# Norms 1 and 2 of a decoder layer, moved from VectorE to ScalarE and GpSimd

## The diff under test

VectorE keeps the statistics of norms 1 and 2; the first half of them is taken as soon as the first half of the row is there, and one small operation, the mean with its sign turned, is new. GpSimd makes the power and multiplies it into that mean. ScalarE then writes `x*scale + bias` over the whole row in one operation. GpSimd multiplies by the gains and adds the biases, in four operations of 128x512 for a tile. The transposed copy of norm 1 is made from the row without gains and biases; they are applied when it is copied out of PSUM, in four operations of 128x128 on each of ScalarE and VectorE, in place of one of 128x512 on each. Norm 2 of the last tile stays on VectorE as it was, but for the earlier half of its statistics. `out2` now waits for GpSimd's part of norm 1. In the "m" and "x" units TensorE's transposes of the probabilities wait for the exponentials, no longer for VectorE's reciprocal.

```diff
-OUT0, LN1A, LN1B, LN1C, HTA, QCA = 10.2, 13.3, 13.35, 14.95, 15.5, 16.6
+OUT0, LN1A, LN1Z, HTA, QCA = 10.2, 13.3, 14.6, 15.5, 16.6
...
-OUT2_AT = ((27.5, 29.5, 29.7, 30.7), (38.4, 39.3, 39.6, 40.7), (43.5, 45.5, 45.7, 48.7), (51.5, 53.5, 53.7, 54.7))
+OUT2_AT = ((27.5, 29.5, 29.7, 30.7), (38.4, 39.3, 39.6, 40.7), (43.5, 45.5, 45.7, 46.9), (51.5, 53.5, 53.7, 54.7))
...
-        ST = sb("ln_stats", [P, 2, 6])
+        ST = sb("ln_stats", [P, 4, 6])
+        ln1_col = sb("ln1_columns", [P, 2, NC])
...
-            EVENTS += [(b + 8.6, "norm_heads", t), (b + LN1A, "ln1_stats", t), (b + LN1B, "ln1_rows", t),
-                       (b + LN1C, "ln1_bias", t), (OUT2_AT[t][3], "ln2_bias", t),
-                       (OUT2_AT[t][2], "ln2_stats", t), (OUT2_AT[t][2] + 0.05, "ln2_rows", t)]
+            EVENTS += [(b + 8.6, "norm_heads", t), (b + OUT0 + 1.1, "ln1_half", t), (b + LN1A, "ln1_stats", t),
+                       (b + LN1Z, "ln1_z", t), (OUT2_AT[t][0] + 0.1, "ln2_half", t), (OUT2_AT[t][2], "ln2_stats", t)]
+            EVENTS += [(b + HTA + 0.2 + 0.3 * i, "ln1_affine", (t, i)) for i in range(4)]
+            if t < NT - 1:
+                EVENTS += [(OUT2_AT[t][3], "ln2_z", t)]
+                EVENTS += [(OUT2_AT[t][3] + 0.2 + 0.3 * i, "ln2_affine", (t, i)) for i in range(4)]
+            else:
+                EVENTS += [(OUT2_AT[t][2] + 0.05, "ln2_rows", t), (OUT2_AT[t][3], "ln2_bias", t)]
...
+        SHIFTS = [name for name in POW if name[0] == "ln1" or name[0] == "ln2" and name[1] < NT - 1]
+
+        def shift(name):
+            at = 2 + 4 * (name[0] == "ln2")
+            return SHIFTS.index(name), MV[:, at:at + 1]
...
-            due = None
-            for name in POW:
-                if name[0] == "lat":
-                    continue
-                if name[0] == "ln3":
-                    break
+            def ln_power(name):
                 powers([name])
-                if due is not None:
-                    store_h2(due)
-                due = name[1] if name[0] == "ln2" else None
+                if name in SHIFTS:
+                    n, cols = power(name)
+                    i, nm = shift(name)
+                    pool.wait_ge(pow_done, n + 1)
+                    pool.tensor_tensor(nm, nm, cols, ALU.mult).then_inc(shift_ready, 1)
+
+            parts_done = 0
+
+            def affine(name, t, i, rows, done):
+
+                v = X[:, t, (i % 2) * 512:(i % 2) * 512 + 512]
+                r = rows[:, i // 2, (i % 2) * 512:(i % 2) * 512 + 512]
+                if i >= 2:
+                    pool.wait_ge(ln_part, parts_done)
+                    pool.tensor_tensor(v, v, r, ALU.add).then_inc(done, 1)
+                else:
+                    pool.tensor_tensor(v, v, r, ALU.mult).then_inc(ln_part, 1)
+
+            for _, what, arg in EVENTS:
+                if what == "values" and arg[0] == "m" and arg[2] == HD - 1:
+                    powers([("mix", arg[1])])
+                elif what in ("ln1_stats", "ln2_stats"):
+                    ln_power((what[:3], arg))
+                elif what in ("ln1_affine", "ln2_affine"):
+                    t, i = arg
+                    if i == 0 and what == "ln1_affine":
+                        pool.wait_ge(aux_done, JOB[("hT", t, 1)] + 1)
+                        pool.wait_ge(ln1_in, 32)
+                    elif i == 0:
+                        pool.wait_ge(ln2_z, t + 1)
+                        pool.wait_ge(ln2_in, 32)
+                    parts_done += i < 2
+                    if what == "ln1_affine":
+                        affine("ln1", t, i, LN1, ln1_done)
+                    else:
+                        affine("ln2", t, i, LN2, ln2_done)
+                        if i == 3:
+                            store_h2(t)
...
+                for i, v in enumerate((ln1_g, ln1_b)):
+                    act.dma_start(ln1_col[:, i, :], v[0, :].rearrange("(p c) -> p c", c=NC)).then_inc(ln1_col_in, 16)
...
-                    copy(H1T[:, 0:4, :], v, aux_act)
+                    act.wait_ge(ln1_col_in, 32)
+                    for c in range(4):
+                        last = act.activation(H1T[:, c, :], v[:, c, :], ACT.Identity, bias=ln1_col[:, 1, c:c + 1],
+                                              scale=ln1_col[:, 0, c:c + 1])
+                    last.then_inc(aux_act, 1)
...
+            def normalise(name, t, done):
+
+                n, cols = power((name, t))
+                i, nm = shift((name, t))
+                act.wait_ge(shift_ready, i + 1)
+                act.activation(X[:, t, :], X[:, t, :], ACT.Identity, bias=nm, scale=cols).then_inc(done, 1)
...
+            def norm_half(name, t, i):
+                k = 2 * (name == "ln2") + i
+                step(dve.bn_stats(ST[:, k, :], X[:, t, i * 512:(i + 1) * 512]))
+
             def norm_stats(name, t):
 
-                for i in range(2):
-                    step(dve.bn_stats(ST[:, i, :], X[:, t, i * 512:(i + 1) * 512]))
+                norm_half(name, t, 1)
+                if t:
+                    dve.wait_ge(ln1_z if name == "ln1" else ln2_z, t)
                 mv = MV[:, 4 * (name == "ln2"):]
-                step(dve.bn_aggr(mv[:, 0:2], ST[:, :, :]))
+                k = 2 * (name == "ln2")
+                step(dve.bn_aggr(mv[:, 0:2], ST[:, k:k + 2, :]))
+                step(dve.tensor_scalar(mv[:, 2:3], mv[:, 0:1], -1.0, None, ALU.mult))
...
+                    if job[0] == "out2":
+                        dve.wait_ge(ln1_done, 2 * (t + 1))
...
-                    dst = H1T[:, 4:8, :] if job[0] == "hT" else AT[:, 4:8, t * P:(t + 1) * P]
-                    dve.tensor_copy(dst, bank[:, :].rearrange("p (c n) -> p c n", c=4)).then_inc(aux_dve, 1)
+                    four = bank[:, :].rearrange("p (c n) -> p c n", c=4)
+                    if job[0] == "hT":
+                        dve.wait_ge(ln1_col_in, 32)
+                        for c in range(4):
+                            last = dve.tensor_scalar(H1T[:, 4 + c, :], four[:, c, :], ln1_col[:, 0, 4 + c:5 + c],
+                                                     ln1_col[:, 1, 4 + c:5 + c], ALU.mult, ALU.add)
+                    else:
+                        last = dve.tensor_copy(AT[:, 4:8, t * P:(t + 1) * P], four)
+                    last.then_inc(aux_dve, 1)
...
-                pe.wait_ge(mixed_p, u + 1)
+                if UNITS[u][0] == "d":
+                    pe.wait_ge(mixed_p, u + 1)
+                else:
+                    pe.wait_ge(exp_done, STEP0[u] + 1)
...
-                    pe.wait_ge(ln1_done if kind == "hT" else ln2_done, t + 1)
+                    if kind == "hT":
+                        pe.wait_ge(ln1_z, t + 1)
+                    elif t < NT - 1:
+                        pe.wait_ge(ln2_done, 2 * (t + 1))
+                    else:
+                        pe.wait_ge(ln2_last, 1)
...
```

More of the change, by code:

```diff
@@ L338, in build @@
         ln1_done, ln2_done, ln3_done = sem("ln1_done"), sem("ln2_done"), sem("ln3_done")
+        ln2_last, ln1_col_in, shift_ready = sem("ln2_last_tile_done"), sem("ln1_columns_in"), sem("ln_shift_ready")
+        ln1_z, ln2_z, ln_part = sem("ln1_normalised"), sem("ln2_normalised"), sem("ln_affine_part")
         h2_stored = [sem(f"h2_stored{t}") for t in range(NT)]
@@ L596, in _ @@
             down_weights(sp, 2, slice(2, 3))
-            sp.wait_ge(ln2_done, NT)
+            sp.wait_ge(ln2_done, 2 * (NT - 1))
+            sp.wait_ge(ln2_last, 1)
             gate_up_weights(sp, 3, slice(3, 4))
@@ L765, in store_h2 @@
             def store_h2(t):
-                pool.wait_ge(ln2_done, t + 1)
+                if t < NT - 1:
+                    pool.wait_ge(ln2_done, 2 * (t + 1))
+                else:
+                    pool.wait_ge(ln2_last, 1)
                 pool.dma_start(h2_rows[t * P:(t + 1) * P, :], X[:, t, :]).then_inc(h2_stored[t], 16)
@@ L986, in copy_job @@
                     copy(AT[:, 0:4, job[1] * P:(job[1] + 1) * P], v, aux_act)
+            def normalise(name, t, done):
[3 more added lines that the diff above has]
+                act.activation(X[:, t, :], X[:, t, :], ACT.Identity, bias=nm, scale=cols).then_inc(done, 1)
             act.wait_ge(gains_ready, 1)
             for _, what, arg in EVENTS:
+                if what == "ln1_z":
+                    normalise("ln1", arg, ln1_z)
+                elif what == "ln2_z":
+                    normalise("ln2", arg, ln2_z)
                 if what == "scores":
@@ L1297, in norm_bias @@
                 dve.scalar_tensor_tensor(v, v, cols, rows[:, 1, :], ALU.mult, ALU.add).then_inc(done, 1)
-                dve.wait_ge(done, t + 1)
+                dve.wait_ge(done, 1)
             def copy_job(job):
@@ L1324, in _ @@
                     norm_stats(what[:3], arg)
[L1325 to L1328, removed]
+                elif what in ("ln1_half", "ln2_half"):
+                    norm_half(what[:3], arg, 0)
                 elif what == "ln2_rows":
@@ L1331, in _ @@
```

(2 more changed lines are left out.)

## The computation

```python
def layer_norm(x, g, b):
    ...
    return ((xf - mu) * lax.rsqrt(var + LN_EPS)).astype(x.dtype) * g + b

def reference(...):
    ...
        mix = hybrid_mixer(h, ...)
        h = layer_norm(DEEPNORM_ALPHA * h + mix, ln1_g[l], ln1_b[l])
        xat = memory_attention(h, mem, mem_w_q[l], mem_w_k[l], mem_w_v[l], mem_w_o[l])
        h = layer_norm(DEEPNORM_ALPHA * h + xat, ln2_g[l], ln2_b[l])
        ffn = moe_ffn(h, router_w[l], router_bias[l], exp_w_gate[l], ...)
        h = layer_norm(DEEPNORM_ALPHA * h + ffn, ln3_g[l], ln3_b[l])
```

## Where the time went without the edit

| | |
|---|---|
| median of the timed runs | 1107.44 us |
| profiled execution, its own time | 1110.6 us |
| its span in the profile | 1108.7 us |
| TensorE (PE) busy, whole span | 1029.8 us (93%) |
| VectorE (DVE) busy | 428.8 us (39%) |
| ScalarE (ACT) busy | 178.8 us (16%) |
| GpSimd (POOL) busy | 298.8 us (27%) |
| 260 to 300 us: PE, DVE, ACT, POOL busy | 35.21, 24.06, 12.29, 3.17 us of 40 |
| 340 to 380 us: PE, DVE, ACT, POOL busy | 33.70, 14.74, 8.12, 3.04 us of 40 |
| granted TensorE clock, share of full speed, 260 to 300 and 300 to 340 us | 0.91, 1.00 |

### One profiled run, no edit

One profiled execution on the slowest core, in us unless ns is written; L12 is line 12 of the kernel. 1 busy time (PEld: TensorE's weight loads), 2 busy tenths in 40 slices (PEclk: granted clock), 3 DMA queues, 4 the chain that ended last, 5 costly groups with the idle time before them and its releaser, 6 DMA issues.

```text
span 1108.7 us, 13307 instructions
## 1 busy us (share of the span) xinstructions
PE 1029.8 (93%) x4735; PEld 634.8 (57%) x4735; DVE 428.8 (39%) x972; ACT 178.8 (16%) x427; POOL 298.8 (27%) x352
## 2 busy tenths in 40 slices
PE   8999998998998888989999999999999999988586
PEld 3444764564646456445666666666666666665342
DVE  0222544454536353873533333232223223222056
ACT  0010122232421112101111112111111111101003
POOL 2001000000001011045445454544454444442014
PEclk9999999888999998999999999999999999999699
DMA  9500035100002604349999999999999999999886
GB/s 385 227 1 0 1 115 202 73 1 0 1 1 109 252 0 161 140 166 398 412 382 409 411 413 410 415 409 410 402 414 410 397 387 411 412 407 395 317 303 251
DMA packets 58171, 288.59 MB, mean 260 GB/s; under 512 B 14121, under 2 KB 14177, under 8 KB 32897
## 3 DMA queue, kind: packets, MB, share of 16 engines
q1 hardware_dynamic: 38880, 250.89, 56.3%
q0 software_dynamic: 16992, 35.71, 8.6%
q10 hardware_dynamic: 2240, 1.22, 0.4%
HBM read 275.68 MB, written 29.88 MB: 276 GB/s over the span
## 4 chain that ended last, share of the span: by engine, by line
PE 72%; DMA 15%; DVE 8%; issue 1%; POOL 1%; ACT 1%; SPq 0%; DVEq 0%; ACTq 0%
PE bank L2009 23%; PE bank L1648 18%; PE bank L1972 11%; DMA expert_slots<-in_exp_w_up 10%; PE bank L1833 5%; PE bank L1653 5%; DMA expert_slots<-in_exp_w_gate 3%; PE bank L1674 3%; DMA expert_slots<-in_exp_w_down 2%; PE bank L1776 2%; PE bank L1903 2%; DVE residual L1580 1%; PE bank L1824 1%; POOL residual L894 1%; PE bank L1760 1%
## 5 line engine op out<-in xcount | busy, mean ns | idle before, releaser
L2009 PE MATMUL bank<-expert_slots,proj 128*64 128x256 f32 (+1 forms) x2112 | 352.7, 385 | 11.9 <-DMA expert_slots<-in_exp_w_gate 8.4
L2009 PEld LDWEIGHTS bank<-expert_slots,proj 128*64 128x64 f32 (+1 forms) x2112 | 265.6, 163 | 101.4 <-issue 44.1
L1972 PE MATMUL bank<-expert_slots,proj 128*64 128x512 f32 (+1 forms) x528 | 178.4, 610 | 13.0 <-DMA expert_slots<-in_exp_w_down 7.8
L830 POOL DMA_INDIRECT proj<-h_rows,mem_k_v x160 | 161.5, 1010 | 49.5 <-issue 41.8
L763 POOL TENSOR_TENSOR rsqrt_io<-rsqrt_io,minus_half 128x1 f32<-128x1 f32 (+2 forms) x20 | 24.0, 1198 | 418.7 <-DVE rsqrt_io L1284 185.3
L1972 PEld LDWEIGHTS bank<-expert_slots,proj 128*64 128x64 f32 (+1 forms) x528 | 65.4, 163 | 99.0 <-issue 96.6
L1340 DVE TENSOR_TENSOR proj<-proj,bank 128x256 f32<-128x256 f32 x53 | 22.3, 421 | 244.3 <-ACT proj L1000 244.2
L1648 PE MATMUL bank<-expert_slots,act_transposed 128*128 128x512 f32 (+2 forms) x280 | 116.6, 572 | 0.0
L1543 DVE STREAM_TRANSPOSE proj<-proj 128x1024 f32<-128x1024 f32 x48 | 97.7, 2036 | 2.0 <-DMA proj<-h_rows,mem_k_v 0.8
L921 ACT ACTIVATE proj<-bank 128x256 f32<-128x256 f32 (+4 forms) x111 | 45.7, 414 | 306.7 <-PE bank L1653 234.1
L1550 DVE COPY weights<-bank 128x512 f32<-128x512 f32 x49 | 33.9, 692 | 153.5 <-PE bank L1972 153.5
(11 more groups left out here) (283 smaller groups left out, 893.9 us busy)
## 6 DMA issues: line engine op xcount, KB each, us to landing
expert_slots<-in_exp_w_gate SPq DMA_DIRECT2D x62, 1024.0 KB, 23.8
expert_slots<-in_exp_w_up SPq DMA_DIRECT2D x62, 1024.0 KB, 26.6
expert_slots<-in_exp_w_down SPq DMA_DIRECT2D x62, 1024.0 KB, 26.0
expert_slots<-y_rows SPq DMA_DIRECT2D x10, 1024.0 KB, 12.8
expert_slots<-in_w_in SPq DMA_DIRECT2D x8, 992.0 KB, 12.4
weights<-in_w_o SPq DMA_DIRECT2D x2, 2048.0 KB, 7.9
act_transposed<-y_rows SPq DMA_DIRECT2D x4, 1024.0 KB, 18.8
proj<-h_rows,mem_k_v POOLq DMA_INDIRECT x160, 8.0
```

The source lines that it names most:

```text
L830: pool.indirect_dma_start(out=XG[p][:, g * 256:(g + 1) * 256], out_offset=None, in_=h2_rows.rearrange("t (q d) -> (t q) d", q=4), in_offse ...
L1972: last = nc.tensor.matmul(y_banks(b)[i][r, :], HT[b % 2][:, c, r], SLOTS[w][1][:, c, i * 512:(i + 1) * 512], start=(c == 0), stop=(c == 1))
L2009: last = nc.tensor.matmul(banks[b % 2][r, g * F_EXP:(g + 1) * F_EXP], XGT[at(b)][:, c, r], gate_up_chunk(w, g, c), start=(c == 0), stop=(c ...
```

## A guess before measuring

It took TensorE, working in fixed order and waiting on VectorE at each norm, to bound the attention stage. Gain 10 less 3 and 2 for added operations and stretched VectorE work: net 5 to 7 us; 1101.0 us, range 1093 to 1108.

## On the chip

Run time went down by 0.91%.

The changed kernel took 1098.24 us, the median of six runs (1093.69 to 1098.47), beside 1107.61 us for the kernel before: a ratio of 0.9909, 95% interval 0.9891 to 0.9928. That is 0.9% faster, 9.4 us. The profiled execution took 1095.5 us, its span is 1093.7 us. The two profiled executions lie 15.0 us apart, more than the medians, because that of before was on the slow side of its runs and that of the changed kernel on the fast side; sizes are therefore taken from the medians, and the profiles are read for where the time went.

A forecast was written before the change was run, and what follows sets the result against it.

The forecast's parts named there:

- the main term of the sum: Attention stage: row operations (at most 10.2 us) and early statistics (4.2 us) leave VectorE's chain; 10 of 14.4 us counted.
- The step that failed: TensorE's transposes in m and x units: no longer waiting for the reciprocal overlaps with the same time, no separate gain.
- 15 us and a little: Attention stage: cap on TensorE's gain, from its 15.0 us of waits for the reciprocals and mixed probabilities.
- GpSimd beside VectorE: Attention stage: 28 GpSimd operations, some 49 us, stretch about 25 us of VectorE work by a sixth: 4 us, half hidden.
- Routing and the experts: After the attention stage: they begin 5 to 7 us earlier and keep their length.
- The small copies: Copy L1312 of 0.69 us becomes four operations of 0.3 us each: 0.5 us more a tile, 2 us in all.
- The strongest rival: GpSimd's queue delays the heads' power, ScalarE's exponentials come late, 3 us a tile: 1114 us; slower by over 0.5%: 0.11.

## Looking back

### Why the prediction was right on the time and wrong on its cause

**The time.** Forecast 1101.0 us with a range of 1093 to 1108; measured 1098.24 us, a gain of 9.4 us where 6 were forecast. Direction and size were right, but the main term of the sum was put down to the wrong part of the change. That the number came out near is in part luck: one part of the change was counted at nothing and another under-priced, and the two errors offset each other.

**The main cause of the gain is the looser wait, by one condition in the diff**: TensorE's transposes in the m and x units wait for ScalarE's exponentials and no longer for VectorE's reciprocal. The reciprocal isn't used by the transposes; VectorE alone needs it later, and it stood in VectorE's queue behind the norm's row operations. The kernel before with that line alone took 1092.74 us against 1107.57 us, and in a second set of runs 1093.85 against 1107.35 us, a ratio of 0.9904 (0.9871 to 0.9937). Everything else in the change without that line took 1101.37 us, a ratio of 0.9954 (0.9919 to 0.9989). The two gains don't add: the whole change, which has both, gave 1098.19 us on the chip on which the line alone gave 1093.85 us. In single profiles, from one product ahead of the first norm to the end of the attention stage, TensorE's standing fell by 1.7 us with everything but the line, by 2.9 us with the line alone and by 6.3 us with both. It is the busy time for the same products that doesn't add: it fell by 1.8, 7.0 and only 3.8 us.

**The step that failed: "The transposes of the m and x units no longer wait for the reciprocal, whose wait overlaps with the same time".** The profile had the wait as its largest entry behind the norms, 9.0 us of 15.0. The prediction counted it as worth nothing beside the row operations and the half statistics taken out of VectorE's way, and credited 10 us to those. Measured by medians, the line alone is worth 13.5 and 14.8 us, the move with the early statistics brings about 6 us without it, and nothing with it (medians 4 to 5 us above the line alone; by single profiles of the attention stage no difference, 214.7 and 214.8 us). The early statistics on top of the line changed nothing (1093.86 us).

**The step that was missing: the clock.** The sum took TensorE's gain to be its shorter standing, at most "15 us and a little". With the line alone the standing, from one product ahead of the first norm to the end of the attention stage, fell by only 2.9 us (27.0 to 24.1). TensorE's busy time for the same 985 instructions fell by 7.0 us (197.8 to 190.7), at a granted clock of 0.98 instead of 0.94. In the kernel before, the clock is at 0.50 of full speed behind four of the norms' waits, for instance from 224 to 230 us after a wait of 3.38 us. Whether the standing brings it about was tried by itself: with all waits kept, and 10.5 us of products without use put on TensorE ahead of them, the kernel took 1102.10 us against 1107.07 us, a ratio of 0.9963 (0.9946 to 0.9980). TensorE's busy time in the same stretch was 200.6 us, so that its own products took 190.1 us instead of 197.8. More work made it faster. These 7 of 10 us explain the profiled gain behind the first norm; the medians differ by 13.5 to 14.8 us, and of the rest of the profiled difference 4.4 us arose ahead of the first norm, where the low clock comes and goes in kernels with either wait, and 1.4 us behind the attention stage. The granted clock rose with the products put in: from 200 to 320 us it was 0.94 before, 0.97 with 6 products a burst and 1.00 with 16.

**GpSimd beside VectorE was under-priced.** The prediction gave the new GpSimd operations 4 us, half of it hidden. They stretched VectorE's head scaling from 1.23 to 2.69 us on average and one mixing operation beside them from 0.48 to 1.15 us (with these operations left out both were back at 1.23 and 0.48 us); TensorE's granted clock in the attention stage was 0.96 with them and 0.99 without, its standing 20.7 and 20.3 us. With 28 GpSimd additions of no use beside the loosened wait, all norms left on VectorE, the kernel took 1105.31 us, a ratio of 0.9988 (0.9963 to 1.0013) to the kernel before, where the loosened wait alone had 0.9904: nearly the whole gain was lost. In that experiment VectorE had more work that could meet GpSimd's than in the changed kernel, so its size doesn't carry over. The size for the change comes from leaving its 28 GpSimd operations out: the attention stage behind the same product took 208.4 us instead of 213.7 and 214.7, so that they cost 5.3 to 6.4 us there, by single profiles. They are the best-supported reason why the move adds nothing to its own best line: without them the stage would be some 6 us shorter than with the line alone (214.8 us). ScalarE's part is small as far as is known: TensorE's waits for the copy of the transposed probabilities rose from 3.2 to 6.0 us, but with the line alone they are 5.9 us, so that the rise comes with the looser wait. What the normalisation adds is seen in TensorE's transposes, whose waits for ScalarE's copies rose from 0.6 to 2.1 us, 1.5 us of it at one place behind two normalisations (2.36 us from 335.01 us on). No run took that alone away. Nor were the four small copies tried alone.

What GpSimd meets and what it doesn't, in the changed kernel's timeline (start us, us, engine, line, operation):

```profile
222.16 2.49 POOL L825 TENSOR_TENSOR residual<-residual,expert_slots 128x512 f32<-128x512 f32 x2 [4.73 <-PE bank L1732]
222.18 1.37 DVE L1389 TENSOR_SCALAR act_transposed<-bank,ln_columns 128x128 f32<-128x128 f32 x4 [1.08 <-issue]
...
223.72 1.15 DVE L1304 TENSOR_SCALAR proj<-proj,max_sum,lam_sc 128x384 f32<-128x384 f32 x1
```

The four operations that read PSUM took 1.37 us together with GpSimd beside them and without it, 0.40 us each in the mean; L1304, from SBUF to SBUF, took 1.15 us, against 0.48 us without GpSimd's operations, and ended 0.2 us after GpSimd's pair. No run shows why the one is stretched and the other is not.

**What held.** Routing and the experts kept their length (665.4 and 665.8 us). The small copies cost about what was forecast, 0.7 us more a tile (1.37 against 0.69 us) where 0.5 was said. The strongest rival, a slower kernel through GpSimd's queue and ScalarE's order, did not come about in the total, though both effects are in the trace.

**What the scatter allows.** The kernel before ran from 1099.04 to 1110.74 us in 21 runs on one chip, and its fastest run had the highest clock (0.982 against a median of 0.973). The 4 us between the change and its one line rest on medians of 10 and 6 runs with overlapping intervals, and the profiles have them outside the stretch behind the norms. That the loosened wait alone carries the whole gain is shown by both sets of runs; that it is better than the whole change is likely by the times, and its cause is open.

### What to carry to other kernels

Before moving work off an engine that others wait for, ask of each wait whether the waiter uses what it waits for: here a wait for a result that the waiter never read, queued behind long row operations, was worth more than moving the operations. Price a standing TensorE by the granted clock behind it and not only by its idle time; here the same 985 instructions took 198 us at a clock of 0.94 and 191 us at 0.98. And when elementwise work goes to GpSimd, price the VectorE operations that run beside it, on the path above all; here two of them took more than twice their time (2.69 against 1.23 us, 1.15 against 0.48 us), and the four that read PSUM took 1.37 us with and without it.

### What the runs showed of the hardware

Work without use can make a kernel faster: 84 more TensorE instructions, 10.5 us of work (7 bursts of 1.50 us), brought 5 us, at a granted clock of 0.980 instead of 0.973 over the span. The low clock also came after a much shorter stand: at 156 us in the kernel before it was 0.50, after TensorE had stood for 0.88 us, and with the looser wait alone, after a stand of 0.89 us, the same stretch was at 1.00; that is part of the scatter, and no run explains it. A longer stand left it at 1.00, the 3.19 us in this line of the kernel before:

```profile
382.23 0.44 PE L1653 MATMUL bank<-ident,proj 128*128 128x128 f32 x2 [3.19 <-DVE max_sum L1231]
```

And the GpSimd power of one column took 1.52 us in the kernel before, where VectorE's row operation ran beside it, and 0.55 to 0.67 us in the changed kernel, where it did not; for the last tile, whose row operations stay on VectorE, it took 1.53 us there too.
